# Output projection beside the last head's chunks, and layer norm by token blocks, in a hybrid decoder layer

## The diff under test

- Ten of the 16 output tiles (`NEARLY = 10`) get 14 of their 16 contraction steps (heads 0 to 6) in the slots of the ninth stage, 30 pieces in 32 slots; VectorE adds each to `ALPHA * x`. The other two steps, with weights kept apart in `WREM`, follow after the head, with a second addition.
- `x` is loaded by tile, ten tiles of them in the ninth stage (two before it). The first eight ring tiles load in the eighth stage, in the slots where a head's weights become free; eight more from chunk 3 of the ninth. The last eight gate tiles get buffers of their own (`PGX`) where `MIXT` was.
- `FRONT` has a kind `sum` for the additions of the statistics, and goes block by block: projection and sums of block 0; projection of blocks 1 and 2 with the normalisation of block 0; gates of block 0 with the sums and the normalisation of block 1; and so on.
- ScalarE walks a list of its own, in which the copies of normalised tiles come behind the next sigmoid.
- Buffers are laid out anew (`X1` in two halves, `SINIT` reversed and moved).

```diff
+NEARLY = 10
+    EARLY = [(dt, bi) for dt in range(4) for bi in range(2)] + [(dt, 2) for dt in range(4)] + [(dt, bi) for dt in range(4, NEARLY) for bi in range(3)]
+    def early_at(c, p):
+        n = 4 * c + p - 2
+        return EARLY[n:n + 1] if n >= 0 else []
...
+        def project_early(dt, bi):
+            t0, nn = FMB[bi]
+            W = ring("out", dt)
+            for c in ((0, 1, 2), (3, 4, 5), (6, 7, 8))[bi]:
+                e.wait_ge(*PB.emptied("ytr", 6, c))
+            b, n = PU.take("early", dt, bi)
+            e.wait_ge(PU.free[b], n)
+            for kt in range(14):
+                ins = e.matmul(PU.t[b][:, 0:nn], W[:, kt, :], MIXT[:, kt, t0:t0 + nn], start=(kt == 0), stop=(kt == 13))
+            ins.then_inc(PU.full[b], 1)
...
+                if st == 8:
+                    for dt, bi in early_at(c, 0):
+                        project_early(dt, bi)
...
+        def project_rest(dt, bi):
+            t0, nn = FMB[bi]
+            e.wait_ge(*wrem_in("wrem"))
+            b, n = PF.take("out", dt, bi)
+            e.wait_ge(PF.free[b], n)
+            for j in range(2):
+                ins = e.matmul(PF.t[b][:, 0:nn], WREM[:, dt, j * 128:(j + 1) * 128], MIXT[:, 14 + j, t0:t0 + nn], start=(j == 0), stop=(j == 1))
+            ins.then_inc(PF.full[b], 1)
...
+    SUM_ORDER = {1: (0, 1, 10, 2, 11, 3, 12, 4, 13, 5, 14, 6, 7, 8, 9, 15), 2: tuple(range(16))}
+    def mix(first, second):
+        done = 0
+        for n, w in enumerate(first):
+            FRONT.append(w)
+            upto = len(second) * (n + 1) // len(first)
+            FRONT.extend(second[done:upto])
+            done = upto
...
+    OUT_ORDER = (10, 0, 11, 1, 12, 2, 13, 3, 14, 4, 15, 5, 6, 7, 8, 9)
+    mix(of_block("out", 0), of_block("sum", 0))
+    later = of_block("out", 1, OUT_ORDER) + of_block("out", 2, OUT_ORDER)
+    FRONT += later[:6]
+    FRONT.append(("stat", 0, 0))
+    mix(later[6:24], norms(0))
+    mix(later[24:] + of_block("pg", 0, range(8)), of_block("sum", 1))
+    FRONT.append(("stat", 0, 1))
+    mix(of_block("pg", 0, range(8, 16)), norms(1))
+    mix(of_block("pg", 1, range(8)), of_block("sum", 2))
+    FRONT.append(("stat", 0, 2))
+    mix(of_block("pg", 1, range(8, 16)), norms(2))
+    FRONT += of_block("pg", 2, range(16))
+    FRONT_ACT, held = [], []
+    for w in FRONT:
+        if w[0] == "norm":
+            held.append(w)
+        elif w[0] == "pg" and any(bi == w[2] for _, _, bi in held):
+            FRONT_ACT += held + [w]
+            held = []
         else:
+            FRONT_ACT += [w] + held
+            held = []
...
+        def residual(dt, bi, full, ps, release):
+            t0, nn = FMB[bi]
+            e.wait_ge(*x1_in[dt]("x1", dt))
+            e.wait_ge(*full)
+            e.scalar_tensor_tensor(x1(dt, bi), x1(dt, bi), ALPHA, ps[:, 0:nn], ALU.mult, ALU.add).then_inc(release, 1)
...
-            if kind == "out":
-                e.wait_ge(*x1_in[i // 2]("x1", i // 2))
+            if kind == "out" and i < NEARLY:
+                e.wait_ge(*PU.emptied("early", i, bi))
                 e.wait_ge(*PF.filled("out", i, bi))
-                e.scalar_tensor_tensor(x1(i, bi), x1(i, bi), ALPHA, PF.tile("out", i, bi)[:, 0:nn], ALU.mult, ALU.add).then_inc(PF.release("out", i, bi), 1)
-            if kind != "norm" and prev is not None:
-                add_square(1, *prev)
-            if kind != "norm":
-                prev = (i, bi) if kind == "out" else None
+                e.tensor_tensor(x1(i, bi), x1(i, bi), PF.tile("out", i, bi)[:, 0:nn], ALU.add).then_inc(PF.release("out", i, bi), 1)
+            elif kind == "out":
+                residual(i, bi, PF.filled("out", i, bi), PF.tile("out", i, bi), PF.release("out", i, bi))
+            elif kind == "sum":
+                add_square(1, i, bi)
...
-                if st == 8 and 0 < c < 5:
-                    load_ring(2 * c - 2)
-                    load_ring(2 * c - 1)
+                if st == 7 and c == 0:
+                    e.dma_start(out=WREM[:], in_=w_out[0:NEARLY, :, 1792:2048].rearrange("d p c -> p d c")).then_inc(wrem_in.done("wrem"), 16)
+                if st == 7 and c in (3, 4, 6, 7):
+                    e.wait_ge(*PU.filled("own", 7, {3: 8, 4: 14, 6: 20, 7: 29}[c]))
+                    if c == 7:
+                        load_x1(0)
+                        load_x1(1)
+                    for i in {3: (0, 1), 4: (2, 3), 6: (4, 5), 7: (6, 7)}[c]:
+                        load_ring(i)
+                if st == 8:
+                    for dt in (2, 3) if c == 0 else (c + 3,) if c + 3 < NEARLY else ():
+                        load_x1(dt)
+                if st == 8 and c >= 3:
+                    for i in {3: (8,), 4: (9,), 5: (10, 11), 6: (12, 13), 7: (14, 15)}[c]:
+                        load_ring(i)
...
-        for i in range(8):
-            e.dma_start(out=X1[:, 2 * i:2 * i + 2, :], in_=xt_own[:, 2 * i:2 * i + 2, :]).then_inc(x1_in[i].done("x1", i), 16)
+        for dt in range(NEARLY, 16):
+            load_x1(dt)
```

More of the change, by code:

```diff
@@ L24 @@
 FMB = ((0, 384), (384, 384), (768, 272))
-RING_TILES = ([("out", i) for i in range(16)] + [("pg", i) for i in range(16)] + [("w1", i) for i in range(8)]
+RING_TILES = ([("out", i) for i in range(16)] + [("pg", i) for i in range(8)] + [("w1", i) for i in range(8)]
               + [t for s in range(1, 8) for t in [("w1", s * 8 + i) for i in range(8)] + [("w2", (s - 1) * 8 + i) for i in range(8)]])
 RING_N = {t: i for i, t in enumerate(RING_TILES)}
+NEARLY = 10
 class Sig:
@@ L206, in build_once @@
     AR.off = gate_end
-    SINIT = AR.alloc([128, 8, 2, 260], F32)
     SF = [AR.alloc([128, 2, 260], F32) for _ in range(2)]
@@ L244, in build_once @@
     TQ = AR.alloc([16, 256], F32)
+    SINIT = AR.alloc([128, 8, 2, 260], F32)
     s_mt, s_dw, s_iw, s_emt, s_den, s_r, s_ex = (SMP[:, i * 4:(i + 1) * 4] for i in range(7))
     AR.off = markA
+    X1A = AR.alloc([128, 8, TOK], F32)
     RING = [AR.alloc([128, 16, 128], BF16) for _ in range(NRING)]
-    X1 = AR.alloc([128, 16, TOK], F32)
+    X1B = AR.alloc([128, 8, TOK], F32)
     X1T = AR.alloc([128, 16, TOK], BF16)
@@ L256, in build_once @@
     LNA = AR.alloc([128, 2, 16], F32)
+    WREM = AR.alloc([128, NEARLY, 256], BF16)
     LASTW = [X1T[:, 2 * i:2 * i + 2, :].rearrange("p a b -> p (a b)")[:, 0:2048].rearrange("p (f c) -> p f c", f=8) for i in range(8)]
@@ L260, in build_once, with x1_tile @@
     assert AR.off <= markA, (AR.off, markA)
+    AR.off = mixt_off
+    PGX = [AR.alloc([128, 16, 128], BF16) for _ in range(8)]
+    assert AR.off <= markA, (AR.off, markA)
+    def x1_tile(dt):
+        return X1A[:, dt] if dt < 8 else X1B[:, dt - 8]
     const_first = Sig(nc, "const_first", tab, 16)
@@ L273, in build_once @@
     small_out = Sig(nc, "small_out", tab, 16)
-    x1_in = [Sig(nc, "x1_in%d" % i, tab, 16) for i in range(8)]
+    x1_in = [Sig(nc, "x1_in%d" % i, tab, 16) for i in range(16)]
     n_out = Sig(nc, "n_out", tab, 16)
@@ L278, in build_once @@
     last_in = [Sig(nc, "last_in%d" % i, tab, 16) for i in range(8)]
+    pgx_in = [Sig(nc, "pgx_in%d" % i, tab, 16) for i in range(8)]
+    wrem_in = Sig(nc, "wrem_in", tab, 16)
     ring_in = [Sig(nc, "ring_in%d" % i, tab, 16) for i in range(NRING)]
@@ L424, in part, with ring @@
             ins.then_inc(PU.full[b], 1)
+        def ring(*key):
+            i = RING_N[key]
+            e.wait_ge(*ring_in[i % NRING](*key))
+            return RING[i % NRING]
+        def project_early(dt, bi):
[8 more added lines that the diff above has]
+            ins.then_inc(PU.full[b], 1)
         def k_transpose(hh, c):
@@ L537, in pe @@
                     part(st, 4 * c + 1)
+                if st == 8:
+                    for dt, bi in early_at(c, 1):
+                        project_early(dt, bi)
                 if st == 0 and c == 0:
@@ L548, in pe @@
                     part(st, 4 * c + 2)
+                if st == 8:
+                    for dt, bi in early_at(c, 2):
+                        project_early(dt, bi)
                 if st:
@@ L561, in pe @@
                     part(st, 4 * c + 3)
+                if st == 8:
+                    for dt, bi in early_at(c, 3):
+                        project_early(dt, bi)
                 if st < 8 and c == 7:
@@ L608, in embed @@
             t0, nn = FMB[bi]
-            W = ring("pg", dt)
+            if dt < 8:
+                W = ring("pg", dt)
+            else:
+                W = PGX[dt - 8]
+                e.wait_ge(*pgx_in[dt - 8]("pg", dt))
             if dt == 0:
@@ L659, in pe @@
         for kind, i, bi in FRONT:
-            if kind == "out":
+            if kind == "out" and i < NEARLY:
+                project_rest(i, bi)
+            elif kind == "out":
                 project(i, bi)
@@ L691, in ring_freed @@
             return PF.filled("ff2", j // 8, j % 8 * 2 + 1, 2)
+        if kind == "out" and j < NEARLY:
+            return PU.filled("early", j, 2)
```

(69 more changed lines are left out.)

## What the kernel has to compute

```python
# 4 retention heads and 4 mLSTM heads, 256 wide each; chunks of 128 tokens
mix = einsum('bte,ed->btd', concatenate([ret_o, m_o], -1), w_out)     # contraction over 2048
x1 = layer_norm(alpha * x + mix, ln1_g, ln1_b)                        # over 2048 features
ff = einsum('btf,fd->btd', square(relu(einsum('btd,df->btf', x1, w_ff1))), w_ff2)
pe = einsum('btp,pd->btd', p, w_pe) * sigmoid(einsum('btd,de->bte', x1, w_pe_gate))
x2 = layer_norm(alpha * x1 + ff + pe, ln2_g, ln2_b)
```

## The kernel as it stood

| | before |
|---|---|
| time, median of 3 runs | 2318.16 us (lowest 2315.6) |
| profiled execution, its own time | 2319.05 us |
| span of its slowest core | 2316.6 us |
| TensorE busy | 2133.7 us, 92% |
| VectorE busy | 1006.7 us, 43% |
| ScalarE busy | 578.7 us, 25% |
| granted TensorE clock, mean by core | 0.955 to 0.959 |

### One profiled run, no edit

The page is one execution under the profiler, slowest core; times in us unless marked ns, Lnnn a source line. Parts: engine busy times, 40 slices in busy tenths (PEclk is TensorE's granted clock), DMA queues, the critical chain, the costliest instruction groups (busy, mean ns, idle before and its releaser), DMA issues.

```text
span 2316.6 us, 42388 instructions; the slowest of 8 cores (2301.1 to 2316.6 us)
## 1 busy us (share of the span) xinstructions
PE 2133.7 (92%) x14658; PEld 1389.0 (60%) x14658; DVE 1006.7 (43%) x2394; ACT 578.7 (25%) x1294; POOL 239.6 (10%) x414
## 2 busy tenths in 40 slices
PE   5899999999899998965997999999999999999895
PEld 2454576666566666642664666666666666666564
DVE  1241125556545454554576532333333333232378
ACT  0001002542434535353234211100101010101135
POOL 2220021121200000011000100000000000000100
PEclk9999999999899999965999999999999999999997
DMA  9576454663745556248922544444444444444513
GB/s 166 87 106 94 80 108 107 166 145 106 165 124 142 138 123 155 83 118 211 183 36 41 101 70 77 73 74 74 76 76 78 73 73 74 76 76 78 101 41 108
DMA packets 119950, 236.34 MB, mean 102 GB/s; under 512 B 10274, under 2 KB 90274, under 8 KB 112194
## 3 DMA queue, kind: packets, MB, share of 16 engines
q0 software_dynamic: 38016, 144.40, 37.1%
q1 hardware_dynamic: 46914, 55.68, 8.4%
q10 hardware_dynamic: 34816, 33.56, 4.2%
HBM read 333.75 MB, written 44.24 MB: 163 GB/s over the span
## 4 chain that ended last, share of the span: by engine, by line
PE 82%; DVE 6%; issue 5%; ACT 3%; DMA 3%; ACTq 1%; DVEq 0%; POOL 0%; another core or an unknown queue 0%; POOLq 0%; SPq 0%
PE ps L632 19%; PE ps L641 15%; PE ps L379 10%; PE ps L423 9%; PE ps L417 9%; PE ps L593 4%; PE ps L618 3%; PE ps L656 2%; PE ps L653 2%; PE ps L510 1%; PE ps L498 1%; DMA C_s<-arena 1%; DMA arena<-xt_pre 1%; DVE arena L942 1%; DVE arena L1118 1%
## 5 line engine op out<-in xcount | busy, mean ns | idle before, releaser
L632 PE MATMUL ps<-arena 128*128 128x384 bf16 (+1 forms) x3072 | 452.6, 310 | 0.0
L632 PEld LDWEIGHTS ps<-arena 128*128 128x128 bf16 x3072 | 300.6, 98 | 150.8
L641 PE MATMUL ps<-arena 128*128 128x384 bf16 (+1 forms) x2304 | 339.5, 310 | 3.0 <-issue 3.0
L641 PEld LDWEIGHTS ps<-arena 128*128 128x128 bf16 x2304 | 225.0, 98 | 117.5 <-issue 4.6
L423 PE MATMUL ps<-arena 128*128 128x256 bf16 (+1 forms) x2304 | 289.5, 282 | 2.4 <-issue 2.3
L1382 ACT ACTIVATE arena<-ps 128x384 f32<-128x384 f32 (+1 forms) x192 | 88.2, 459 | 706.0 <-PE ps L632 706.0
L379 PE MATMUL ps<-arena 128*128 128x512 bf16 x1024 | 228.9, 386 | 29.4 <-DMA arena<-xt_pre 24.4
L423 PEld LDWEIGHTS ps<-arena 128*128 128x128 bf16 (+1 forms) x2304 | 223.2, 100 | 53.4 <-issue 17.8
L1152 DVE TENSOR_TENSOR arena<-arena 128x384 bf16<-128x384 f32 (+1 forms) x192 | 99.8, 520 | 354.0 <-ACT arena L1382 354.0
L417 PE MATMUL ps<-arena 128*128 128x384 bf16 (+1 forms) x1536 | 239.6, 311 | 0.1
L1165 DVE TENSOR_TENSOR arena<-arena,ps 128x384 f32<-128x384 f32 (+1 forms) x288 | 148.4, 515 | 200.7 <-PE ps L641 159.1
(11 more groups left out here) (185 smaller groups left out, 2027.3 us busy)
## 6 DMA issues: line engine op xcount, KB each, us to landing
arena<-w_ff_t POOLq DMA_DIRECT2D x128, 512.0 KB, 6.2
arena<-w_in_t POOLq DMA_DIRECT2D x48, 1024.0 KB, 10.4
arena<-st_ret SPq DMA_DIRECT2D x64, 256.0 KB, 4.0
retS_s<-arena ACTq DMA_DIRECT2D x64, 256.0 KB, 3.4
arena<-st_C SPq DMA_DIRECT2D x64, 256.0 KB, 3.0
C_s<-arena ACTq DMA_DIRECT2D x64, 256.0 KB, 2.5
arena<-xt_own SPq DMA_DIRECT2D x8, 1040.0 KB, 23.2
arena<-w_out_t POOLq DMA_DIRECT2D x16, 512.0 KB, 11.6
```

Source lines behind the costliest of these rows:

```text
L632: ins = e.matmul(PF.t[b][:, 0:nn], W[:, kt, :], X1T[:, kt, t0:t0 + nn], start=(kt == 0), stop=(kt == 15))
L641: ins = e.matmul(PF.t[b][:, 0:nn], W[:, fl, (dt % 2) * 128:(dt % 2) * 128 + 128], HT[:, s % 2, fl, t0:t0 + nn], start=(fl == 0), stop=(fl ...
```

## On the chip

Faster: a run takes 0.67% less time than it did.

The changed kernel took 2300.19 us (median of 4 runs), the kernel before 2317.2 us on the same chip: ratio 0.9933, 95% interval 0.9921 to 0.9944. That is 17 us faster; 2279 had been forecast, 39 us faster.

The account below looks back on a forecast made before the run. TensorE was taken to bound the kernel nearly everywhere except the last head's stage. From 2318 us, 46 saved in projection and gates and 7 added in that stage gave 2279 us, range 2249 to 2306.

Parts of the forecast that it names:

- The step that failed: Last head's stage: 30 early pieces, 64 us, fill TensorE's waiting or half-clock time; stage goes from 90 us to 97.
- the forecast's 64: Price in us of the 30 early projection pieces, with 14 of 16 steps, moved into the last head's stage.
- The 7 us: Growth forecast for the last head's stage over 90 us, with added residual and weight tile loads keeping transfers tight.
- The one row cited for the free time: Last head's stage before: TensorE busy 6.87 of 20 us at half clock, DMA engines 0.96 busy.
- the front: Projection and gates, from behind the last head to the feed-forward: 225 us for 271, 46 saved.
- the bubbles behind the shorter projection: TensorE idle time in projection and gates: 22 us in block 0 and another 18 later, against 22 before.
- the matmuls there at 185: TensorE matmuls left in projection and gates behind the last head: 185 us.
- The chain of addition, square and two sums of block 0: Front, block 0: 16 tiles at 0.55 + 0.52 + 1.10 us each, some 35 us.
- The other outcome named: Last head's stage: added loads hold state transfers, clock stays at half, early pieces cost 128 us; kernel 2330 us.
- The sum, mended: Whole kernel: forecast as 2318 - 46 + 7 = 2279 us.

## Afterwards

### Why the prediction was right and wrong

**The step that failed: that the 64 us of early pieces fill time in which TensorE waits or runs at half clock, so that the last head's stage grows by 7 us only.** It grew by 33.5, from 86.5 to 120.0 (31.5 on the slowest cores). This is the main cause of the small gain. With the pieces run behind the head instead of beside its chunks, and eight weight loads with them, head and pieces took 141.1 us and the kernel 2321.5: beside the chunks the pieces hide 21 of their 63.8 us, the rest is paid in the stage.

**Why they hide no more.** Pieces stand only between the head's chunks. The start and the end of the stage, 25.3 us with TensorE idle for 13 to 15 of them, have none, and are as long after as before. The stretch between was 64.3 us, 37.8 of it the head's own matmuls at half clock. Beside the pieces the clock there is 0.97 and the own matmuls take some 20 us, but 20 and the forecast's 64 are 84 already, 20 more than the stretch had, even with TensorE never idle. The pieces then took 68.8 instead of 64 (the first alone 4.59, where the others of its size take 2.3 to 2.5), and 6.9 us of waits stayed: 20 + 5 + 7 us is the growth on the slowest core. A single chunk shows the same: with no transfer wait it takes 6.29 us, 5.19 of them the head's own matmuls; with four pieces in it the clock is full, the own matmuls take 2.98, and the chunk 12.15 us, so that the pieces cost 5.86 of their 8.82.

**The reading behind that step.** The 7 us had no working of their own. The one row cited for the free time, a stretch of 20 us with TensorE busy 6.87 us at half clock and the transfers at 0.96, lay in the longest transfer wait; but the stage as a whole misleads as well. TensorE was busy 49.83 of its 89.58 us at a mean clock of 0.54, some 27 us at full clock, which leaves 63 us: room for nearly all of the 64, if the two ends could be filled. And the transfer waits in the chain (40.5 us on the slowest core) were no idle time of that size: with most other loads moved behind the head it had no such wait, and its stage was 12 us shorter, since while a transfer holds one step back, work of the head that would have taken time later goes on. The Trainium skill ("Perfetto Trace Analysis", section "Identifying the Most-Contended Engine") says that TensorE's busy share is a poor measure of how far it is from its limit, because pipelined matmuls look smaller in a trace. Here the share misleads for another reason, the clock: nearly the same matmuls of one chunk are 5.19 us busy at the granted half rate (1.2 GHz) and 2.98 us at the full rate (2.4 GHz).

**Right, in part by luck: the front.** Forecast 271 to 225 us, measured 269.7 to 218.0. Two errors went against each other: the bubbles behind the shorter projection (time in which TensorE is idle) were sized at 40 us and are 24; the matmuls there at 185, and TensorE is busy 195.7, at a granted clock of 0.94 where the kernel before had 0.98. The chain of addition, square and two sums of block 0 was put at 35 us; it runs from 1128.8 to 1161.0, 32.2.

**Right, and of more weight than forecast: the new order.** With the pieces beside the chunks but the old order of the front, the front takes 243.3 us and the kernel 2323.2. The new order with the pieces behind the head gave 2321.5. So each half alone brings nothing (2318.6 for the kernel before on that chip), and the two together 17 us: pieces taken out of the front take with them the matmuls under which the layer norm was hidden (with the old order TensorE is then idle 43.6 us in the front, against 19.7 before the change and 24.2 after it), and only the new order gives that back.

**The other outcome named, 2330 us with half clock in the stage and the pieces at twice their price, did not come:** the clock was 0.97 where the pieces stand, 0.72 in the 15.6 us before them.

The sum, mended: 2318 + 33.5 - 51.7 = 2300, the measured time.

What stays open: how the stage would be with the pieces in other slots. Three pieces at each end and three to a chunk made it 134 to 137 us; the slot ahead of the row matmuls, which covers a wait for VectorE, was then empty in most chunks, and TensorE waited there 15.0 us instead of 4.0, but the clock was lower too and the two weren't separated. With only the last three at the tail it was 117 us on six of eight cores; the other two met transfer waits.

### What to carry to other kernels

Before work is moved beside a latency-bound stage, its free time is to be priced only in the stretch where the filler can stand: the engine's own work there at the clock that the filler brings, the filler's price in that place, and the waits that stay. Neither the most idle stretch, nor the stage as a whole, nor the waits in the chain give it: here 40.5 us of transfer waits were worth 12, and 64 us of matmuls hid 21. What leaves a later stage takes with it the cover of that stage's other work, so the later stage has to be reordered in the same step. In a queue that is walked in order, the slot counts: a filler belongs where the engine would wait. Here a chunk with that slot empty and three pieces took 13.79 us, one with four 12.15.

### What the runs showed of the hardware

- A matmul pair of the head (L536, 16 rows by 256 columns) advances the chain by 0.54 to 0.58 us at a granted clock of 0.50 and by 0.32 at 1.00. From 1020 to 1080 us the clock on the slowest core, in stretches of 20 us, stood at 0.50 to 0.59 in every run whose last head ran without pieces, and at 0.95 to 1.00 in the changed kernel: here the filler also sped up its neighbours.
- With eight weight loads delayed behind the head in the kernel before, the transfers of the following stretch became slow as well as crowded: from 1120 to 1200 us the DMA engines were 0.98 busy and moved 57 GB/s, and a weight tile landed 72.2 us after its issue (median), against 20.0 in the kernel before between 1100 and 1160. Why they moved so little at that share wasn't found; the chain names another core or an unknown queue.
